# Moving four early stores of a hybrid encoder layer from ScalarE to SyncE, and loosening one TensorE wait on two tiles

## The chip, the core and the metric

The kernel runs on one core of a Trainium2 chip. Five instruction streams work side by side and meet only through semaphores: TensorE (PE, matmuls; its weight loads are listed apart as PEld), VectorE (DVE), ScalarE (ACT), GpSimd (POOL) and SyncE (SP), which here only issues DMAs. The metric is the device time of one execution in microseconds. Lower is better.

## The reference

One layer of a streaming encoder over 320 tokens (256 of a prompt, 64 of a running stream). A layer norm is followed by one wide projection, whose columns feed three token mixers and three gates; then come a merge and a mixture of 64 experts:

```python
u = x @ w_in
u_gate, u_gla, u_rwkv, u_ssm = _split(u, (N_GATE, GLA_PROJ, RWKV_PROJ, SSM_PROJ))
o_gla, s_gla = _gla_mixer(u_gla, ...)
o_rwkv, shift_new, s_rwkv = _rwkv7_mixer(u_rwkv, ...)
o_ssm, conv_new, s_ssm = _mamba2_mixer(u_ssm, ...)
merged = g[:, :, 0] * (o_gla @ gla_wo) + g[:, :, 1] * (o_rwkv @ rwkv_wo) + g[:, :, 2] * (o_ssm @ ssm_wo)
h = _layer_norm(DN_ALPHA * x + merged @ w_out, ln1_g, ln1_b)
h = _layer_norm(DN_ALPHA * h + _moe(h, ...), ln2_g, ln2_b)
```

The RWKV-7 mixer first mixes each projected row with the row before it (`us = u + (full[:, :-1] - u) * mu`). This study concerns the projection `x @ w_in` and that mixing.

## The kernel before

The projection is cut into 115 tiles of 128 columns. Tile n is computed for all 320 tokens, leaves PSUM, is worked on in SBUF and is stored to the DRAM tensor `projected` (`ut` in the code), from which the mixers later read their rows. Tiles 0 to 25 are the RWKV columns, tile 26 holds small leftovers, tiles 27 to 50 are columns of the convolution, and so on.

Three stretches of the program matter here, and each engine's work stands in the order in which it is written.

**The ring, tiles 0 to 3.** TensorE computes a tile with eight 128 by 320 matmuls (each is two instructions in the profile) into PSUM bank 6 (even tiles) or 7 (odd ones). Tiles 0 and 1 are done in parts (`first_part`), tiles 2 and 3 by `project_part` (L640). It counts `tile_done` up by one for each tile. ScalarE's `move` (L1307) waits for `tile_done`, copies the tile from PSUM to SBUF (`STG`) and counts `tile_moved`. VectorE's `shift` (L1724) mixes neighbouring rows into `CV` and counts `tile_mixed`. The store of `CV` to `projected` is issued by ScalarE at the end of `move` (L1330) after a wait for `tile_mixed`. `tile_moved` starts at 2, so TensorE's wait for `n + 1` at L645 means for tiles 2 and 3 that the tile two places back has left its bank.

**The pairs, tiles 4 to 27.** Twelve pairs of tiles are computed with seven products each (`project_pair`, L654) in banks 0 to 5. GpSimd forms the weight sums that they need (`weight_sums`), ScalarE keeps four products of each pair (`keep`, L1335) and later finishes both tiles (`paired_edges`, L1357), and VectorE combines (`quads`) and mixes (`paired_shift`). SyncE loads the weights (`paired`, L344, each load after a wait for `tile_done`) and issues the stores of these tiles (`paired_out`, L362, each after a wait for `tile_mixed`). The weights of pairs 0 and 1 go to buffers of their own, those of pairs 2 and 3 into the ring's weight buffers.

**The head, tiles 28 to 31, and after.** TensorE goes back to `project_part` in banks 6 and 7. After tile 29 it waits for the end of the phase on all four engines and for `rw_low`, and runs the small matmuls of `front_lora` (L743, the matmul at L750) and `front_norms` (L757), with which the RWKV recurrence over five chunks of 64 tokens starts. `rw_low` comes from ScalarE's `front_low` (L1379), which stands right behind the move of tile 28 in ScalarE's program. `move` also waits until the last store from the same one of the four SBUF buffers has landed:

```python
act.wait_ge(sem("tile_done"), n + 1)
act.wait_ge(sem(f"store_done{i}"), (m + 1) * 16)
```

With n = 28 this is m = 7 and i = 0: eight increments of 16, the last of which is that of tile 24's store.

Of the kernel before, what the change touches and what calls it, by code (L numbers as in the profile page):

```python
# [35 lines left out]
RING = 4  # L36
PRE = 28
# [36 lines left out]
def hybrid_layer(nc, io):  # L74

    ctx = ExitStack()
    with ctx:
        sems = {}

        def sem(name):  # L80
            if name not in sems:
                sems[name] = ctx.enter_context(nc.semaphore(name))
            return sems[name]
# [49 lines left out]
        def head(ap, h):  # L133

            return ap[64 * h:64 * h + 64]
# [5 lines left out]
        def bank(b, *shape, n=512):  # L141
            return shaped(PS[:, b, 0:n], *shape)
# [59 lines left out]
        def head_row(n):  # L202

            return n if n < 16 or n >= T_MISC else n + 8 if n < 18 else n - 2

        def pair_weights(p):

            return (EARLY, WR)[p // 2 % 2], 2 * (p % 2)
# [115 lines left out]
        def _(sp):  # L324
# [5 lines left out]
            def weights(m, i, first=False):  # L330

                n = m * RING + i
                if not first:
                    sp.wait_ge(sem("tile_done"), n - RING + 1)
                sp.dma_start(WR[:, i, :, :], io['w_in'][n, :, :, :]).then_inc(sem(f"weights_in{i}"), 16)
# [8 lines left out]
            def paired(p):  # L344

                ring, a = pair_weights(p)
                for k in range(2):
                    n = RING + 2 * p + k
                    if p > 1:
                        sp.wait_ge(sem("tile_done"), n - 2 * RING + 1)  # L350
                    landed = f"early_in_or_rows_in{a + k}" if ring is EARLY else f"weights_in{a + k}"
                    sp.dma_start(ring[:, a + k, :, :], io['w_in'][head_row(n), :, :, :]).then_inc(sem(landed), 16)
# [9 lines left out]
            def paired_out(p):  # L362

                for n in (RING + 2 * p, RING + 2 * p + 1):
                    i = n % RING
                    if n < T_MISC:
                        sp.wait_ge(sem("tile_mixed"), n + 1)
                        sp.dma_start(ut[head_row(n), :, :, HIST:CW], CV[:, i]).then_inc(sem(f"store_done{i}"), 16)
                    elif n < T_XBC:
                        sp.wait_ge(sem("tile_moved"), n + 3)  # L370
                        sp.dma_start(ut[n, :, :, :], STG[:, i, :, :]).then_inc(sem(f"store_done{i}"), 16)

            def stored(e):

                for i in range(RING):
                    sp.wait_ge(sem(f"store_done{i}"), 16 * ((e - 1 - i) // RING + 2))

            def first_rows(a, e, landed):

                sp.dma_start(USS[:, 0, a:e], ut[a:e, :, 0, HIST:CW].rearrange("t p w -> p t w")).then_inc(sem(landed), 16)  # L380

            for p in range(2, 4):
                paired(p)
            for p in range(PAIRS):
                if p + 4 < PAIRS:
                    paired(p + 4)
                if p + 2 >= PAIRS:
                    for n in range(RING + 2 * (p + 2), RING + 2 * (p + 2) + 2):
                        weights(n // RING, n % RING)
                if p > 0:  # L390
                    paired_out(p - 1)
                if p == 5:
                    stored(10)
                    first_rows(0, 10, "rw_us0")
                if p == 9:
                    stored(18)
                    first_rows(10, 16, "rw_us0")
                    first_rows(24, 26, "rw_us0")
# [238 lines left out]
        def _(pe):  # L637
            mm, turned = nc.tensor.matmul, nc.tensor.transpose

            def project_part(m, i, ks):  # L640

                n = m * RING + i
                if ks[0] == 0:
                    pe.wait_ge(sem(f"weights_in{i}"), (m + 1) * 16)
                    pe.wait_ge(sem("tile_moved"), n + 1)  # L645
                for k in ks:
                    last = mm(PS[:, 6 + i % 2, 0:NTOK], WR[:, i, k, :], H0T[:, k, :], start=(k == 0), stop=(k == KT - 1))  # L647
                if ks[-1] == KT - 1:
                    last.then_inc(sem("tile_done"), 1)

            def project(m, i):
                project_part(m, i, range(KT))
# [122 lines left out]
            def rwkv(c, ahead):  # L775

                def fill(f, ks=range(KT)):
                    project_part(c * (FILL // RING) + (N_RW + f) // RING, (N_RW + f) % RING, ks)
# [108 lines left out]
            def ssm(c):  # L887
                def fill(f, ks=range(KT)):
                    project_part(c * (FILL_S // RING) + (N_SSM + f) // RING, (N_SSM + f) % RING, ks)
# [232 lines left out]
            for t in range(TT3):  # L1122
                pe.wait_ge(sem("shared_free"), t + 1)
                for f in range(2):
                    for h in range(2):
                        out = PS[:, 4 + 2 * t + h, :] if t < 2 else head(PS, h)[:, 4 + h, :]
# [117 lines left out]
            n = NP - 1  # L1244
# [20 lines left out]
            with pe.If(more > 0):  # L1265
                pe.wait_ge(sem("added"), TT3)
                with pe.Fori(0, NP) as m:
                    for b in range(NBLK - 1):
                        n = m * (NBLK - 1) + (NP + b)
# [7 lines left out]
        def _(act):  # L1277
            def a_(out, in_, f, **kw):
                return nc.scalar.activation(out, in_, f, **kw)  # L1279
# [24 lines left out]
            for i in range(RING):  # L1304
                nc.scalar.sem_inc(sem(f"store_done{i}"), 16)

            def move(m, i):  # L1307

                n = m * RING + i
                mixed = isinstance(n, int) and T_XBC <= n < T_XBC + 24  # L1310
                act.wait_ge(sem("tile_done"), n + 1)
                act.wait_ge(sem(f"store_done{i}"), (m + 1) * 16)
                src = bank(6 + i % 2, NCH, L, n=NTOK)
                a_(STG[:, i, 1:NPC, 0:HIST], src[:, 0:NPC - 1, L - HIST:L], ACT.Copy)
                a_(STG[:, i, 0:NCH:NPC, 0:HIST], HISTS[:, n, :, :], ACT.Copy)
                a_(STG[:, i, :, HIST:CW], src, ACT.Copy)
                if mixed:
                    k = n - T_XBC
                    a_(CVO[:, :, k, :], src[:, NPC - 1:NCH, L - HIST:L], ACT.Copy)
                    if k >= RING:  # L1320
                        act.wait_ge(sem(f"conv_stored{i}"), k // RING * 16)
                    a_(CV[:, i], src, ACT.Identity, scale=VEC[:, V_CW + 72 + k:V_CW + 73 + k], bias=VEC[:, V_CB + k:V_CB + k + 1])
                elif isinstance(n, int) and n < T_MISC:
                    a_(SHO[:, :, n], src[:, NPC - 1:NCH, L - 1], ACT.Copy)
                act.drain().then_inc(sem("tile_moved"), 1)  # L1325
                if mixed:
                    return
                if isinstance(n, int) and n < T_MISC:
                    act.wait_ge(sem("tile_mixed"), n + 1)
                    act.dma_start(ut[n, :, :, HIST:CW], CV[:, i]).then_inc(sem(f"store_done{i}"), 16)  # L1330
                    return
                act.wait_ge(sem("tile_moved"), n + 3)
                act.dma_start(ut[n, :, :, :], STG[:, i, :, :]).then_inc(sem(f"store_done{i}"), 16)
# [28 lines left out]
                act.drain().then_inc(sem("tile_moved"), 2)  # L1362

            for n in range(RING):
                move(n // RING, n % RING)
            for p in range(PAIRS):
                X, Z, W = (quad_sum(3 * (p % 2) + x) for x in range(3))
                keep(p, 1, 0, X)
# [31 lines left out]
            def rwkv(c, late, ahead):  # L1400
                def fill(f):
                    move(c * (FILL // RING) + (N_RW + f) // RING, (N_RW + f) % RING)
# [39 lines left out]
            for n in range(PRE, N_RW):  # L1442
                move(n // RING, n % RING)
                if n == PRE:
                    front_low(0)
                if n == PRE + 1:
                    front_decay(0)
                if n == PRE + 2:
                    root(RN, "rw_ssc", 1, "rw_rn")
                    front_exp(0)  # L1450
# [171 lines left out]
            with act.If(more > 0):  # L1622
                with act.Fori(0, NP) as m:
                    for b in range(NBLK - 1):
                        n = m * (NBLK - 1) + (NP + b)
# [1099 lines left out]
```

## Time and profile before

| | |
|---|---|
| median of 3 runs | 1503.18 us |
| lowest, highest | 1500.32, 1503.73 us |
| profiled execution, its own time | 1503.54 us |
| its span, first to last instruction | 1501.7 us |
| mean granted TensorE clock | 0.993 |
| TensorE busy | 1449.1 us, 96% of the span |
| VectorE, ScalarE, GpSimd busy | 666.1, 407.0, 179.0 us |

Times in the rows are microseconds from the start of the span unless marked ns. "Idle before <-releaser" is how long an engine had nothing to do before a row, and what ended that. A matmul's end is modelled and reaches a little past the start of the next one. Granted clock 1.00 is 2.4 GHz and 0.50 is 1.2 GHz.

### The profile page before, as it was taken

How to read it: one execution, taken by the hardware profiler on the slowest of the kernel's cores; microseconds unless marked ns; L12 is line 12 of the kernel's file. 1: busy time of each engine (PE TensorE's matmuls, PEld its weight loads, DVE VectorE, ACT ScalarE, POOL GpSimd, SP SyncE). 2: the span in 40 equal slices, each digit the busy share in tenths (PEclk: the TensorE clock that was granted, in tenths of full speed). 3: DMA queues.
4: the chain of work that ended last, by engine and by line, in shares of the span. 5: the costliest groups of instructions: out<-in, count | busy, mean ns of one | idle time of the engine just before them, and what ended most of it. 6: DMA issues, size and time to landing. Idle time of an engine off the chain costs nothing.

```text
span 1501.7 us, 31845 instructions
## 1 busy us (share of the span) xinstructions
PE 1449.1 (96%) x13359; PEld 1032.1 (69%) x13359; DVE 666.1 (44%) x1258; ACT 407.0 (27%) x920; POOL 179.0 (12%) x155
## 2 busy tenths in 40 slices
PE   6999999999999999999999999999999999999995
PEld 5998667677776777767666765767576667676751
DVE  6345778875645777734541114522212111121227
ACT  2334534343323544435430101111111111111111
POOL 3682113122010000000000000000100000010000
PEclk9999999999999999999999999999999999999998
DMA  8587466463344444664577538699999999999984
GB/s 291 161 165 143 137 188 183 119 202 108 107 120 149 125 116 117 199 176 141 157 220 261 160 101 361 239 356 396 420 424 429 428 428 427 427 428 427 428 347 184
DMA packets 157037, 375.31 MB, mean 250 GB/s; under 512 B 101724, under 2 KB 110316, under 8 KB 139232
## 3 DMA queue, kind: packets, MB, share of 16 engines
q1 hardware_dynamic: 138304, 345.13, 64.7%
q0 software_dynamic: 6576, 16.48, 3.2%
q10 hardware_dynamic: 12016, 11.71, 2.3%
q8 instruction: 103, 1.69, 0.5%
q14 instruction: 38, 0.31, 0.1%
HBM read 327.14 MB, written 51.95 MB: 252 GB/s over the span
## 4 chain that ended last, share of the span: by engine, by line
PE 84%; DVE 6%; DMA 3%; DVEq 2%; issue 2%; ACT 1%; SPq 1%; ACTq 1%
PE PS L647 22%; PE PS L1176 15%; PE PS L1026 8%; PE PS L1195 7%; PE PS L1143 7%; PE PS L664 6%; PE PS L729 3%; DVE region L1637 2%; PE PS L1148 2%; PE PS L1064 2%; DVE region L1644 2%; PE PS L737 2%; DMA region<-projected 1%; PE PS L1159 1%; SPq L536 1%
## 5 line engine op out<-in xcount | busy, mean ns | idle before, releaser
L647 PE MATMUL PS<-h0T,region 128*128 128x320 f32 x1424 | 409.9, 440 | 4.6 <-ACTq L1325 2.3
L647 PEld LDWEIGHTS PS<-h0T,region 128*128 128x128 f32 x1424 | 265.6, 191 | 118.8 <-issue 18.2
L1279 ACT ACTIVATE region<-PS 128x320 f32<-128x320 f32 (+6 forms) x384 | 147.0, 394 | 654.8 <-PE PS L647 236.0
L1176 PE MATMUL PS<-region 128*64 128x512 f32 x1024 | 228.8, 592 | 0.0
L1176 PEld LDWEIGHTS PS<-region 128*64 128x64 f32 x1024 | 124.4, 137 | 92.2 <-issue 32.0
L1279 ACT ACTIVATE region<-region 128x256 f32<-128x256 f32 (+11 forms) x229 | 99.2, 463 | 157.6 <-DMA region<-projected 38.2
L1026 PE MATMUL PS<-region 128*128 128x320 f32 x512 | 138.6, 433 | 2.5 <-DMA region<-wo 2.4
L1637 DVE TENSOR_TENSOR region<-region 128x256 f32<-128x256 f32 (+10 forms) x188 | 116.0, 639 | 26.0 <-ACTq L1325 5.9
L1026 PEld LDWEIGHTS PS<-region 128*128 128x128 f32 x512 | 97.0, 190 | 43.6 <-issue 2.1
L1279 ACT ACT_TABLE_LOAD x80 | 102.6, 1283 | 72.5 <-DMA region<-projected 56.2
L1195 PE MATMUL PS<-region,history 128*64 128x512 f32 x512 | 119.7, 597 | 0.9 <-ACTq L1599 0.5
L1143 PEld LDWEIGHTS PS<-region,h 128*128 128x128 f32 x864 | 100.6, 192 | 22.3 <-issue 22.2
L2553 POOL DMA_INDIRECT expert_rows<-region,row_index x25 | 24.4, 977 | 722.6 <-DVEq L2332 722.6
L1143 PE MATMUL PS<-region,h 128*128 128x128 f32 x864 | 108.1, 278 | 0.3 <-issue 0.3
L1637 DVE TENSOR_TENSOR history<-region,PS 128x256 f32<-128x256 f32 x32 | 13.5, 421 | 196.4 <-ACTq L1594 196.3
L1644 DVE SCALAR_TENSOR_TENSOR region<-region,feature_vectors 128x320 f32<-128x320 f32 (+1 forms) x103 | 75.6, 734 | 54.8 <-ACTq L1362 41.0
L2304 DVE COPY region<-PS 128x512 f32<-128x512 f32 x32 | 22.1, 691 | 163.2 <-PE PS L1159 81.0
L1637 DVE TENSOR_TENSOR region<-PS,region 128x1024 f32<-128x1024 f32 (+3 forms) x49 | 38.2, 806 | 124.2 <-PE PS L1026 95.3
L1195 PEld LDWEIGHTS PS<-region,history 128*64 128x64 f32 x512 | 56.1, 137 | 38.4 <-issue 13.7
L1279 ACT ACTIVATE region<-PS,region 128x512 f32<-128x512 f32 x33 | 22.7, 687 | 157.9 <-PE PS L1195 157.8
L729 PEld LDWEIGHTS PS<-region 64*64 64x64 f32 x2720 | 49.3, 134 | 16.2 <-issue 11.0
L729 PE MATMUL PS<-region 64*64 64x64 f32 (+1 forms) x2720 | 55.3, 227 | 3.6 <-DVEq L1873 2.7
(221 smaller groups left out, 1443.0 us busy)
## 6 DMA issues: line engine op xcount, KB each, us to landing
region<-moe_w SPq DMA_DIRECT2D x64, 2048.0 KB, 17.7
region<-moe_w SPq DMA_DIRECT2D x64, 1024.0 KB, 15.1
region<-w_in SPq DMA_DIRECT2D x115, 512.0 KB, 5.6
region<-wo SPq DMA_DIRECT2D x32, 512.0 KB, 3.8
projected<-region ACTq DMA_DIRECT2D x64, 167.5 KB, 3.7
expert_rows<-region SPq DMA_DIRECT2D x20, 512.0 KB, 6.7
region<-expert_rows SPq DMA_DIRECT2D x5, 2048.0 KB, 13.4
region<-projected SPq DMA_DIRECT2D x10, 768.0 KB, 6.6
```

The source lines that it names most:

```text
L647: last = mm(PS[:, 6 + i % 2, 0:NTOK], WR[:, i, k, :], H0T[:, k, :], start=(k == 0), stop=(k == KT - 1))
L664: last = mm(out, lhs(k), rhs(k), start=start and k == 0, stop=k == KH - 1, skip_group_check=True)
L729: last = mm(head(out(j), 1 - x if across and j > 3 else x), head(lhs(j), x), head(rhs(j), x), **kw)
L737: last = mm(head(out(j), 1 - x if across and j > 3 else x), head(lhs(j), x), head(rhs(j), x), start=first and a == 0, stop=end, skip_group ...
L1026: last = mm(PS[:, b, 0:NTOK], WR[:, q, k, :], OT[:, 8 * q + k, :], start=(k == 0 and q < 3), stop=(k == KT - 1 and q != 2))
L1064: last = mm(PS[:, 2 * t + h, :], MG[:, k, t * 128:t * 128 + 128], WOUT[:, k, h * 512:h * 512 + 512], start=(k == 0), stop=(k == KT - 1))
L1143: last = mm(bank(h, 4, 128)[:, k], H0[:, t, (4 * h + k) * 128:(4 * h + k) * 128 + 128], OH[:, p, t, :], start=(h == 0 and k == 0 and t == ...
L1176: last = mm(PS[tiles(i), 2, :], XE[:, k, tiles(i)], W13[r][i][:, k * 512:k * 512 + 512], start=(k == 0), stop=(k == KT - 1))
L1195: last = mm(PS[tiles(i), 5 + h, :], HIDT[:, f, tiles(i)], W2[r][i][:, f * D + h * 512:f * D + h * 512 + 512], start=(f == 0), stop=(f == 1))
L1279: return nc.scalar.activation(out, in_, f, **kw)
L1637: return dve.tensor_tensor(out, a, b, op)
L1644: return dve.scalar_tensor_tensor(out=out, in0=a, scalar=s, in1=b, op0=op0, op1=op1)
```

## The change

It has two edits. The first takes the stores of tiles 0 to 3 out of ScalarE's `move` (with `out=False` it returns after counting `tile_moved`) and gives them to SyncE, as `paired_out(-2)` and `paired_out(-1)` behind the weight loads of pairs 2 and 3. They are the same transfers with the same wait for `tile_mixed`. The second edit alters the number that TensorE waits for before tiles 28 and 29: 6 (the two at the start and the moves of tiles 0 to 3, the last users of banks 6 and 7) in place of 29 and 30 (all the paired tiles finished by ScalarE).

```diff
@@ -381,6 +381,7 @@
 
             for p in range(2, 4):
                 paired(p)
+                paired_out(p - 4)
             for p in range(PAIRS):
                 if p + 4 < PAIRS:
                     paired(p + 4)
@@ -642,7 +643,7 @@
                 n = m * RING + i
                 if ks[0] == 0:
                     pe.wait_ge(sem(f"weights_in{i}"), (m + 1) * 16)
-                    pe.wait_ge(sem("tile_moved"), n + 1)
+                    pe.wait_ge(sem("tile_moved"), RING + 2 if n in (PRE, PRE + 1) else n + 1)
                 for k in ks:
                     last = mm(PS[:, 6 + i % 2, 0:NTOK], WR[:, i, k, :], H0T[:, k, :], start=(k == 0), stop=(k == KT - 1))
                 if ks[-1] == KT - 1:
@@ -1304,7 +1305,7 @@
             for i in range(RING):
                 nc.scalar.sem_inc(sem(f"store_done{i}"), 16)
 
-            def move(m, i):
+            def move(m, i, out=True):
 
                 n = m * RING + i
                 mixed = isinstance(n, int) and T_XBC <= n < T_XBC + 24
@@ -1323,7 +1324,7 @@
                 elif isinstance(n, int) and n < T_MISC:
                     a_(SHO[:, :, n], src[:, NPC - 1:NCH, L - 1], ACT.Copy)
                 act.drain().then_inc(sem("tile_moved"), 1)
-                if mixed:
+                if mixed or not out:
                     return
                 if isinstance(n, int) and n < T_MISC:
                     act.wait_ge(sem("tile_mixed"), n + 1)
@@ -1362,7 +1363,7 @@
                 act.drain().then_inc(sem("tile_moved"), 2)
 
             for n in range(RING):
-                move(n // RING, n % RING)
+                move(n // RING, n % RING, False)
             for p in range(PAIRS):
                 X, Z, W = (quad_sum(3 * (p % 2) + x) for x in range(3))
                 keep(p, 1, 0, X)
```

On ScalarE, at the ring, the program of before has this behind tile 0's copies (`region<-PS` rows read a tile out of PSUM, L1330 is the store):

```order
L1279 ACTIVATE region<-PS 128x2
L1330 DMA projected<-region 640x1x64 [waits tile_mixed]
L1279 ACTIVATE region<-PS 128x3x3 [waits store_done1,tile_done]
L1279 ACTIVATE region<-history 128x2x3
L1279 ACTIVATE region<-PS 128x5x64
```

In the changed program the same place (one line further down in the file) reads:

```order
L1280 ACTIVATE region<-PS 128x2
L1280 ACTIVATE region<-PS 128x3x3 [waits store_done1,tile_done]
L1280 ACTIVATE region<-history 128x2x3
L1280 ACTIVATE region<-PS 128x5x64
```

The DMA and its wait for VectorE no longer stand between the move of one tile and the move of the next. On SyncE, behind the loads of the start, the difference of the two programs is:

```order
-L352 DMA region<-w_in 128x1024 [waits tile_done] x8
+L352 DMA region<-w_in 128x1024 [waits tile_done] x2
+L368 DMA projected<-region 640x1x64 [waits tile_mixed] x2
+L352 DMA region<-w_in 128x1024 [waits tile_done] x2
+L368 DMA projected<-region 640x1x64 [waits tile_mixed] x2
+L352 DMA region<-w_in 128x1024 [waits tile_done] x4
```

Two stores now stand ahead of the weight loads of pair 3 (tiles 10 and 11) and two ahead of those of pair 4. TensorE's order of instructions is the same in both programs; only the number in its wait before tiles 28 and 29 differs.

## Rows read from the trace of the kernel before

**Rows 1.** Page, part 1: busy time, share of the span, instructions

```profile
PE 1449.1 (96%) x13359; PEld 1032.1 (69%) x13359; DVE 666.1 (44%) x1258; ACT 407.0 (27%) x920; POOL 179.0 (12%) x155
```

**Rows 2.** Timeline of TensorE, tile 2 to pair 0

```profile
26.05 4.47 PE L647 MATMUL PS<-h0T,region 128*128 128x320 f32 x16
32.81 6.23 PE L647 MATMUL PS<-h0T,region 128*128 128x320 f32 x16 [2.30 <-ACTq L1325]
38.88 1.25 PE L664 MATMUL PS<-h0T,region 128*128 128x160 f32 x8
39.97 1.25 PE L664 MATMUL PS<-region 128*128 128x160 f32 x8
42.33 1.35 PE L664 MATMUL PS<-region 128*128 128x160 f32 x8 [1.10 <-ACTq L1339]
```

**Rows 3.** Timeline of ScalarE, same stretch: moves, stores, first keep

```profile
31.21 0.68 ACTq L1330 DMA_DIRECT2D projected<-region  x1
31.98 0.18 ACT L1279 ACTIVATE region<-PS 128x9 f32<-128x9 f32 x1 [7.67 <-DVEq L1732]
...
39.09 0.18 ACT L1279 ACTIVATE region<-PS 128x9 f32<-128x9 f32 x1 [3.33 <-PE PS L647]
...
41.95 0.71 ACT L1279 ACTIVATE region<-PS 128x160 f32<-128x160 f32 x2 [2.20 <-PE PS L664]
```

**Rows 4.** Timeline of VectorE, same stretch: the mixing of tile 0

```profile
28.08 1.60 DVE L1637 TENSOR_TENSOR region<-region 128x320 f32<-128x320 f32 x1
29.77 1.38 DVE L1644 SCALAR_TENSOR_TENSOR region<-region,feature_vectors 128x320 f32<-128x320 f32 x1
```

**Rows 5.** Windows of tiles 2 and 3: PE, PEld, clock, DMA share, GB/s

```profile
26.05:30.52 4.47, 4.47 (x16) 2.85 (x16) 1.00 0.69 257
32.81:39.04 6.23, 6.23 (x16) 3.84 (x16) 0.73 0.45 106
```

**Rows 6.** Timeline of GpSimd: first weight sum of pair 3

```profile
56.31 1.27 POOL L2455 TENSOR_TENSOR region<-region 128x512 f32<-128x512 f32 x1 [0.23 <-issue]
```

**Rows 7.** Waits of TensorE, 26 to 145: in total, times, longest us

```profile
PE PS L664 <- ACTq L1339: 1.1, 1, 1.1
```

**Rows 8.** Timeline of TensorE, end of the pairs to `front_lora`

```profile
130.45 1.25 PE L664 MATMUL PS<-h0T,region 128*128 128x160 f32 x8
133.44 8.85 PE L647 MATMUL PS<-h0T,region 128*128 128x320 f32 x32 [1.74 <-ACTq L1362]
142.86 1.16 PE L750 MATMUL PS<-region 64*64 64x64 f32 x64 [0.57 <-ACTq L1385]
```

**Rows 9.** Timeline of ScalarE: move of tile 28 and `front_low`

```profile
138.07 0.18 ACT L1279 ACTIVATE region<-PS 128x9 f32<-128x9 f32 x1 [4.80 <-PE PS L647]
...
142.44 0.26 ACT L1279 ACTIVATE region<-region 128x64 f32<-128x64 f32 x1
```

**Rows 10.** SyncE's issue of tile 24's store, and DMA view: landings

```profile
129.61 0.57 SPq L368 DMA_DIRECT2D projected<-region  x1
region<-w_in SPq DMA_DIRECT2D x1, 512.0 KB, 5.9
projected<-region SPq DMA_DIRECT2D x1, 160.0 KB, 8.2
```

**Rows 11.** Timeline of TensorE: two later gaps

```profile
201.66 0.33 PE L737 MATMUL PS<-region 64*64 64x64 f32 x3 [1.75 <-issue]
...
265.70 1.30 PE L737 MATMUL PS<-region 64*64 64x64 f32 x23 [1.49 <-issue]
266.93 3.64 PE L647 MATMUL PS<-h0T,region 128*128 128x320 f32 x8
```

**Rows 12.** Windows after those gaps: all engines, clock, DMA, GB/s

```profile
266.00:269.40 3.40, 3.40 (x26) 2.50 (x22) 2.17 (x4) 3.23 (x8) 0.00 (x0) 0.50 0.94 303
201.66:206.00 4.34, 4.18 (x57) 3.10 (x59) 2.98 (x5) 4.09 (x10) 0.00 (x0) 1.00 0.81 255
133.50:142.30 8.80, 8.79 (x32) 5.91 (x32) 4.22 (x8) 4.12 (x9) 1.92 (x2) 1.00 0.72 116
```

## The prediction

> **What bounds the kernel now.** I read the page's busy shares first: TensorE works 1449.1 us of a 1501.7 us span [rows 1]. No other engine is near that, so a change can pay only where it closes a gap of TensorE or lets it run at a higher clock. Next I followed TensorE's timeline through the two places that the diff touches, and asked of each gap who ended it.
>
> At the ring, tile 2 runs from 26.05 for 4.47 us. Tile 3 starts at 32.81 after 2.30 us of nothing, released by ScalarE's `tile_moved` at L1325 [rows 2]. That is the move of tile 1, which begins only at 31.98. Ahead of it stands ScalarE's store of tile 0, issued at 31.21, and ahead of that a wait of 7.67 us that VectorE's `tile_mixed` ended [rows 3]: the mixing of tile 0 ran from 28.08 and ended at 29.77 + 1.38 = 31.15 [rows 4]. Tile 1 itself was finished when tile 2 began, at about 26.2. So ScalarE stood behind VectorE with a finished tile in PSUM. The same happens behind tile 3: its move begins at 39.09, again a mixing and a store follow, and the first keep of pair 0 can run only at 41.95 [rows 3]. TensorE waits for that keep before the third product, 1.10 us, until 42.33 [rows 2].
>
> A third loss lies inside tile 3. It takes 6.23 us where tile 2 took 4.47, at a mean granted clock of 0.73 against 1.00 [rows 5]: part of it ran at 1.2 GHz, shortly after the 2.30 us gap.
>
> At the head, TensorE stops at the end of pair 11 (130.45 + 1.25 = 131.70) and starts tile 28 at 133.44, 1.74 us later, released by ScalarE's L1362. Tiles 28 and 29 take 8.85 us together, and after a further 0.57 us `front_lora` starts at 142.86, released by ScalarE's `front_low` [rows 8].
>
> **First edit, the stores of tiles 0 to 3.** Removed from ScalarE: four waits for `tile_mixed` and four DMA issues (0.68 us for the first [rows 3]). ScalarE then moves tile 1 as soon as it is done, about 26.3, and needs what it needed before, from 31.98 to TensorE's start at 32.81, or 0.83 us. Bank 7 is free at about 27.1. TensorE asks for it at the end of tile 2. A modelled matmul end reaches past the next start by 0.16 us (tile 3 ends at 32.81 + 6.23 = 39.04 and the next product starts at 38.88 [rows 2]), so back to back a tile occupies 4.47 − 0.16 = 4.31 us. Tile 3 starts at 26.05 + 4.31 = 30.36, and free at 27.1 is 3.3 us early. At full clock it ends at 34.67, where pair 0 began at 38.88 before: 4.21 us won, of which 32.81 − 30.36 = 2.45 is the gap and 6.07 − 4.31 = 1.76 the clock.
>
> Then come two products of 39.97 − 38.88 = 1.09 us each, so the third could start at 34.67 + 2.18 = 36.85. It needs the keep of the first product, which ends at 34.67 + 1.25 = 35.92. ScalarE has moved tile 3 by then: the 34.8 at which it can start, plus the 0.66 us of the same four copies as at 39.09, gives about 35.5. The two keeps of 41.95 take 0.71 us, one of them about 0.35, and TensorE's row starts 0.38 after 41.95 began. The third product is released at 35.97 + 0.38 = 36.35, half a microsecond early. It starts at 36.85 in place of 42.33. **The term is 5.48 us**: 2.45 + 1.76 + 1.27.
>
> Added to SyncE: four issues of about 0.6 us, each behind a wait for VectorE. What stands behind them is the loads of pair 3 (tiles 10, 11) and of pair 4. VectorE mixes tile 1 right after tile 0: 31.15 + 1.60 + 1.38 = 34.2 if both instructions stay as slow as tile 0's [rows 4]. The load of tile 10, which could have gone at about 30.4, goes at about 34.9, and with the 5.9 us landing of such a load [rows 10] it is there at 40.8. GpSimd is the first to want pair 3: at 56.31 before [rows 6], 5.5 earlier after, 50.8. The cover is 10 us and the cost is zero; were it gone, each microsecond of lateness would be one of TensorE's. The stores of tiles 2 and 3 leave at about 36 and 37.3, ahead of loads that wait anyway for pair 0's fifth product. And between 26 and 145 us the view of waits has a single wait of a product (L664), the 1.10 us already counted [rows 7], so TensorE sets the pace through all twelve pairs and nothing there absorbs the gain.
>
> **Second edit, the wait of tiles 28 and 29.** Times here are those of before; all would lie 5.5 us earlier. TensorE can start tile 28 at 131.7 instead of 133.44, and is done with tile 29 about 1.8 us earlier, at 140.5. What comes next is `front_lora`, which waits for ScalarE. ScalarE's chain is the move of tile 28 (138.07), `front_low` with two table loads, its sigmoid at 142.44, and TensorE at 142.86 [rows 8, 9]: 4.79 us from the start of the move, all of it in one engine. So the gain is what that move gains. Tile 28 is now done at about 136.25. But the move has a second condition, the landing of tile 24's store from the same buffer. That store is issued at 129.61 and lands 8.2 us later, at 137.8 [rows 10]. The move started at 138.07, so this condition was met only 0.26 us before it was needed. **The term is 0.2 us** if the store lands as before; the lower bound is 0, and the upper is 1.74 + 0.1 if the store is down by 136.25. I take 0.2, because the store and the load in the same queue ahead of it (5.9 us [rows 10]) are issued at the same moments relative to the pairs as before. The rest of the 1.74 us is not saved: it goes in front of `front_lora`, where 0.57 becomes about 2.1 us.
>
> The Trainium skill has a page, "DMA: Bandwidth & Descriptors", whose section "Anatomy of one DMA" gives a DMA a fixed cost of about 2 us plus its bytes at 436 GB/s, measured on GpSimd's path. By that the estimate for this 160 KB store would be 2.4 us, down near 132, and the second term 1.8 instead of 0.2. The trace disagrees with 8.2 us, and I go by the trace.
>
> **Sum.** 1503.54 (the profiled execution's own time) − 5.48 − 0.2 = 1497.9. The median of the three runs lies 0.4 below that execution, and a new clock fall, below, would lie above. I say **1498.0**.
>
> **The rivals.**
>
> *A, the forecast: 1498.0.* Both terms as above, with no more clock falls later than before. Chance 0.42.
>
> *B, the gap that is made bigger costs a clock fall.* After the gap of 2.30 us the clock fell [rows 2, 5], and after that of 1.49 us before 265.70 too: 0.50 from 266.00 to 269.40 [rows 11, 12]. After 1.75 us (before 201.66) and after 1.74 us (before 133.44) it stayed at 1.00 [rows 8, 11, 12]. The new gap of 2.1 us lies nearer to 2.30. A fall cost 1.76 us within tile 3; the one at 266 stretched eight matmuls from 2.15 (half of 4.31) to 270.50 − 266.93, or 3.64 by its row less 0.07, so about 1.4 us. Here it would fall on `front_lora` and tile 30, whose moves ScalarE's next chain waits for. Time: 1497.9 + 1.2 to 1.7 = 1499.1 to 1499.6. Two gaps of four bore a fall, and part of one can pass while TensorE waits anyway. Chance 0.28.
>
> The Trainium skill, "TensorE: Matmul & The Clock Gate", section "What's actually happening", says that the slow clock is the resting state and that activity lifts it. That would make B the normal outcome of a gap this long. The rows say two times of four.
>
> *C, the store lands early enough, or the head gains otherwise.* If tile 24's store is down by 136.3 the second term is whole: 1503.54 − 5.5 − 1.8 = 1496.2. Against it stands the 8.2 us. Chance 0.09.
>
> *D, only the gaps are won.* The clock falls elsewhere in place of the fall in tile 3, or 2 to 3 us are given back in the recurrence: 1503.54 − 3.7 = 1499.8, to 1501. Chance 0.14.
>
> *E, no gain because the wait of tile 3 stays.* If `tile_moved` for tile 1 were late for another cause, the time stays near 1503.3. Nothing in the rows speaks for it: ScalarE is idle for 7.67 us there. Chance 0.04.
>
> *F, slower.* SyncE blocked behind the stores of tiles 0 to 3 delivers the weights of pairs 3 and 4 late, and TensorE waits in each pair. The cover computed above is 10 us for pair 3; it decides from a lateness of 10 us, and the kernel is slower than before only from 15.7 us, when the 5.7 gained are eaten. VectorE's mixing of tile 1 would have to end near 50. At 20 us of lateness: 1497.9 + 10 = 1508. Chance 0.03.
>
> **How the numbers follow.** A, B and C span 1496.2 to 1499.6. To leave out no more than 2 in 10 the range takes A, B and C whole with the scatter that the three runs show below their median, and the better part of D: **1496.0 to 1500.4**. What this kernel's measurement can tell from no change is 0.2%, 3.0 us, so faster means under 1500.2. A, B, C and half of D: 0.86. The other half of D and E: 0.11. F: 0.03.
>
> **What would show each step.** Right: TensorE's row of tile 3 follows tile 2 without idle time and takes 4.5 us at clock 1.00; the third product of pair 0 has no ScalarE wait and starts near 36.8; the last product of pair 11 near 125; tile 28 starts within 0.2 us of its end; ScalarE's move of tile 28 is released by a DMA on `projected`, not by TensorE; the gap before `front_lora` is about 2 us and `front_lora` starts near 137.2. Wrong: a TensorE gap in pair 3 or 4 released by `w_in` or by GpSimd; the move of tile 28 released by TensorE (C); a window at 0.50 behind `front_lora` (B). The prediction fails if a store on SyncE's queue lands so much later, or earlier, that the buffer waits move, or if the clock falls are placed anew in every run and outweigh the terms.

## The result, and the profile after

The first timing gave 1494.31 us median (1492.68 to 1495.74, four runs) against 1502.49 (1500.32 to 1503.73), a ratio of 0.9947 with a 95% interval of 0.993 to 0.9964. The interval leaves out 1, so the change is faster, as forecast, but the time is 3.7 us under the forecast of 1498.0 and outside its range of 1496.0 to 1500.4. Three more timings of the same kernel gave ratios of 0.9962, 0.9947 and 0.9964. Over all of them the change has a median of 1495.7 us (28 runs) and the kernel before one of 1502.5 (79 runs). By means the gain is 6.5 us, with a standard error of about 0.5.

The page of the changed kernel, part 1 (busy time, share, instructions), answers to [rows 1]:

```profile
PE 1447.2 (97%) x13359; PEld 1031.0 (69%) x13359; DVE 667.6 (45%) x1258; ACT 406.9 (27%) x920; POOL 179.6 (12%) x155
```

The span is 1493.9 us, 7.8 shorter. TensorE's busy time fell by only 1.9 us, about what the half clock had cost in tile 3, so the rest came out of its gaps. Its timeline at the ring answers to [rows 2]:

```profile
26.01 8.78 PE L648 MATMUL PS<-h0T,region 128*128 128x320 f32 x32
34.62 1.25 PE L665 MATMUL PS<-h0T,region 128*128 128x160 f32 x8
35.71 2.34 PE L665 MATMUL PS<-region 128*128 128x160 f32 x16
```

Tiles 2 and 3 are one row, 8.78 us for 32 matmuls. No bracket stands in front of anything: the gaps of 2.30 and 1.10 us are gone. The third product is within the 16 at 35.71 and starts at 36.80, where 36.85 was forecast. The windows view of that row (PE, PEld, DVE, ACT, POOL, clock, DMA share, GB/s) answers to [rows 5]:

```profile
26.01:34.79 8.78, 8.78 (x36) 6.25 (x35) 8.24 (x6) 1.33 (x8) 7.30 (x5) 1.00 0.48 170
```

ScalarE's timeline, against [rows 3], shows why. Each move now follows the tile that it reads, and the first keep follows the first product:

```profile
26.21 0.18 ACT L1280 ACTIVATE region<-PS 128x9 f32<-128x9 f32 x1 [1.94 <-PE PS L693]
...
34.82 0.18 ACT L1280 ACTIVATE region<-PS 128x9 f32<-128x9 f32 x1 [3.64 <-PE PS L648]
...
35.91 0.30 ACT L1280 ACTIVATE region<-PS 128x160 f32<-128x160 f32 x1 [0.42 <-PE PS L665]
```

VectorE is as late as before, later even (tile 1 is mixed at 34.26 + 0.55 = 34.81, where 34.2 was forecast), and it is now SyncE that waits for it. VectorE's mixing of tile 1, and SyncE's stores and loads:

```profile
31.72 2.46 DVE L1638 TENSOR_TENSOR region<-region 128x320 f32<-128x320 f32 x1
34.26 0.55 DVE L1645 SCALAR_TENSOR_TENSOR region<-region,feature_vectors 128x320 f32<-128x320 f32 x1
```

```profile
31.66 3.78 SPq L368 DMA_DIRECT2D projected<-region  x2
35.49 1.12 SPq L352 DMA_DIRECT2D region<-w_in  x2
36.65 1.51 SPq L368 DMA_DIRECT2D projected<-region  x2
39.44 1.08 SPq L352 DMA_DIRECT2D region<-w_in  x2
```

At the head, TensorE's timeline answers to [rows 8], ScalarE's to [rows 9]:

```profile
126.32 8.85 PE L648 MATMUL PS<-h0T,region 128*128 128x320 f32 x32 [0.25 <-issue]
136.56 1.16 PE L751 MATMUL PS<-region 64*64 64x64 f32 x64 [1.38 <-ACTq L1386]
```

```profile
131.76 0.18 ACT L1280 ACTIVATE region<-PS 128x9 f32<-128x9 f32 x1 [4.12 <-DMA projected<-region]
...
136.13 0.26 ACT L1280 ACTIVATE region<-region 128x64 f32<-128x64 f32 x1
```

Tile 28 starts 0.25 us after the pairs. But the move of tile 28 is released by a DMA on `projected`, no longer by TensorE, and 1.38 us of idle time stand before `front_lora`. The stall moved, as forecast. In the DMA view tile 24's store, issued at 123.98, took 7.7 us to land, after 8.2 in [rows 10].

Laid beside each other instruction by instruction, the two traces are 5.53 us apart at the third product of pair 0, 5.63 at the last product of pair 11, 6.30 at `front_lora`, and 7.8 at the end. So 1.5 us arose behind `front_lora`, where the kernels are the same code.

### The profile page after: what moved, and what is told of

Its sections match the earlier page's. It is cut to its first block, busy times and chain, and to the rows that moved or that the text cites. A ratio compares the mean times of both kernels' runs of the same rounds, so it can differ in the third digit from the quotient of the medians.

```text
span 1493.9 us, 31845 instructions
## 1 busy us (share of the span) xinstructions
PE 1447.2 (97%) x13359; PEld 1031.0 (69%) x13359; DVE 667.6 (45%) x1258; ACT 406.9 (27%) x920; POOL 179.6 (12%) x155
## 4 chain that ended last, share of the span: by engine, by line
PE 83%; DVE 6%; DMA 4%; DVEq 2%; issue 2%; ACT 1%; SPq 1%; ACTq 1%
PE PS L648 21%; PE PS L1177 15%; PE PS L1027 8%; PE PS L1196 7%; PE PS L1144 7%; PE PS L665 6%; PE PS L730 3%; PE PS L1149 2%; DVE region L1645 2%; PE PS L1065 2%; DVE region L1638 2%; PE PS L738 1%; DMA region<-w_in 1%; PE PS L1160 1%; PE PS L1185 1%
## 6 DMA issues: line engine op xcount, KB each, us to landing
region<-moe_w SPq DMA_DIRECT2D x64, 1024.0 KB, 16.1
```

## The experiments

**More profiles of the same two kernels.** These four carry no edit. They ask what an unchanged kernel does from one execution to the next.

> The kernel before, unchanged, for a second profile. Two theories of the 1.5 us that the change won behind front_lora. Scatter: the stretch from the start of front_lora to the end of the span (1358.8 us in the profile of before, 1357.3 in that of the change) is drawn anew in every execution, so this profile may show anything from 1356.5 to 1359.5. Systematic: it is 1358.8 again, within 0.4, whenever the stores are ScalarE's. The early part, up to front_lora at 142.9, is 142.9 within 0.3 under both.

> The changed kernel, unchanged, timed in five rounds. Scatter theory: ratio about 1 - 6.5/1503 = 0.9957, nearer to the 6.3 us that the profile shows up to front_lora than to the 8.2 us of the first medians; the stretch from front_lora on between 1356.5 and 1359.5. Systematic theory: ratio 0.9947 again, and the stretch 1357.3 within 0.4. The first part ends with front_lora at 136.6 under both, the move of tile 28 released by the landing of tile 24's store.

> The changed kernel a third time, on the same chip as the next three. In three profiles so far with the loosened wait, front_lora came 10.79, 11.49 and 11.55 us after the last product of the pairs, and 11.46 in all five profiles without it. Theory: the second edit wins what tile 24's store happens to leave, 0 to 0.7 us, and the rest of the scatter comes from clock falls behind front_lora, which are placed anew: 0 to 3 falls of some 1.7 us each. Expected: front_lora at 136.5 to 136.8, ratio to before 0.9955, within 0.001. Rival, that the first timing (0.9947) is the true size and something behind front_lora is shortened for good: 0.9947, and a stretch from front_lora to the end of at most 1357.5 us.

> The changed kernel, a fourth time. Scatter theory: ratio 0.9958 within 0.001, the stretch behind front_lora anywhere from 1355 to 1363. Shortening theory: ratio 0.9947 again and the stretch below 1357.5. Under both front_lora comes 10.3 to 11.5 us after the last product of the pairs.

Two further profiles of before had these expectations:

> The kernel before, a third profile. Scatter theory: front_lora at 142.9 within 0.3, one to three clock falls behind it, and a stretch from there to the end anywhere from 1356 to 1363.5 us (1358.9 and 1361.8 so far), overlapping the three of the change (1357.3, 1356.9, 1356.2). Shortening theory: above 1358.5.

> The kernel before, a fourth profile, as the third: scatter theory 1356 to 1363.5 us behind front_lora, shortening theory above 1358.5.

Measured, in order: 1506.57 us for the second profile of before; ratios of the change 0.9962 (0.9948 to 0.9976), 0.9947 (0.9932 to 0.9962) and 0.9964 (0.9951 to 0.9978); and 1501.80 and 1502.69 us for the last two of before. The four profiles of each, by the start of `front_lora`, the distance to it from the start of the last matmul of the pairs, and the stretch from it to the end of the span. A clock fall is a stretch at granted clock 0.50 between others at 1.00; the last 12.6 to 15.2 us of each span, which also run at 0.50, aren't counted:

| profile | `front_lora` | from last product | stretch behind | clock falls behind |
|---|---|---|---|---|
| before | 142.86 | 11.46 | 1358.9 | 1 |
| before_again | 142.86 | 11.46 | 1361.8 | 3 |
| before_third | 141.86 | 11.47 | 1358.2 | 1 |
| before_fourth | 142.74 | 11.47 | 1358.2 | 2 |
| after | 136.56 | 10.79 | 1357.3 | 1 |
| after_again | 136.73 | 11.49 | 1356.9 | 1 |
| after_third | 136.35 | 10.34 | 1356.2 | 1 |
| after_fourth | 137.08 | 11.18 | 1358.5 | 1 |

Up to `front_lora` the change wins 142.58 − 136.68 = 5.9 us on the mean. Behind it the two kernels overlap: two profiles of before have 1358.2 and one of the change 1358.5, where the shortening theory asked for above 1358.5 and below 1357.5. That theory is out, but mine had misses too: after_third came out at its rival's numbers (0.9947 and 1356.2), the 1361.8 of before_again lies outside both of its ranges, and before_third reached `front_lora` 1.0 us sooner than expected, since VectorE had tile 0 mixed at 30.06 instead of 31.15.

Does the change make the falls behind `front_lora` rarer? The table alone could suggest it, with 7 in the four profiles of before and 4 in the others. The runs' mean granted clocks say no: over the 75 runs of before that have one on record the mean is 0.9926, over the 28 of the change 0.9936. A fall of 3.4 us at half the clock lowers the mean of 1500 us by 0.0011 (an estimate from these numbers), so the difference of 0.0010 is one fall, the one in tile 3.

Over all 18 profiles of this study the stretch behind goes with the clock falls in it: the nine with none or one have a mean of 1357.0, the five with two 1358.3, the four with three 1362.5 (variants of the kernel are among them, so this is a trend and not a price). One of these four, the first edit alone, shows where it comes from: TensorE's timeline at the merge, then the windows (columns as above), once with the fall and once the same window numbers in the profile of the change.

```profile
797.53 6.80 PE L1027 MATMUL PS<-region 128*128 128x320 f32 x18 [1.96 <-DMA region<-wo]
798.20:801.70 3.50, 3.50 (x9) 2.19 (x8) 0.00 (x0) 0.50 (x1) 0.00 (x0) 0.53 1.00 308
```

```profile
796.47 3.77 PE L1027 MATMUL PS<-region 128*128 128x320 f32 x13 [0.98 <-DMA region<-wo]
798.20:801.70 3.50, 3.50 (x15) 2.47 (x14) 0.00 (x0) 0.00 (x0) 0.00 (x0) 1.00 1.03 273
```

The same wait for the same load is 1.96 us long in one execution, with half the clock behind it, and 0.98 in the other, without. Why the load came later isn't shown.

**Each edit alone.** The first edit is kept and the second undone, and the other way round:

```diff
-                    pe.wait_ge(sem("tile_moved"), RING + 2 if n in (PRE, PRE + 1) else n + 1)
+                    pe.wait_ge(sem("tile_moved"), n + 1)
```

> Only the first edit: SyncE issues the stores of tiles 0 to 3, the wait before tiles 28 and 29 as before. My theory: 5.5 us, ratio 0.9963; front_lora starts at 142.86 - 5.6 = 137.3; TensorE is idle 1.74 us before tile 28. Rival (second edit worth its whole 1.74 us): 8.2 - 1.8 = 6.4, and then the other single edit wins 1.8.

> Only the second edit: the loosened wait before tiles 28 and 29, stores as before. My theory: 0.2 to 0.7 us, ratio 0.9995 to 1, since the move of tile 28 waits for tile 24's store in place of TensorE; tile 28 starts 0.25 us after the pairs and the idle time reappears ahead of front_lora. Rival: 1.8 us, ratio 0.9988.

> The first edit alone once more, to be set against after_third on the same chip. Theory: the same time as after_third within 0.7 us (the second edit is worth 0 to 0.7). Rival (the second edit worth its whole 1.74): 1.8 us slower than after_third.

Measured: the first edit alone 0.9955 (0.9942 to 0.9969) and, again, 0.9962 (0.9948 to 0.9976), the second alone 0.999 (0.998 to 1.0). In its two profiles the first edit alone brings `front_lora` to 137.35 and 137.11, still 11.46 and 11.47 us behind the last product. With the second edit alone the distance is 11.55: that profile won nothing by it. So, up to `front_lora`, the first edit is nearly all of the change. The times do not settle what the second is worth. On one chip the first edit alone has a median 0.4 us below that of the change (1496.86 and 1497.22), on the other one 2.0 us above it (1497.09 and 1495.08), which is the rival's 1.8, and the second edit alone is 1.5 us under before.

**The first edit in halves.** SyncE takes the stores of tiles 0 and 1 (`n > 1` leaves 2 and 3 to ScalarE), or those of tiles 2 and 3; the second edit is undone in both.

```diff
-                paired_out(p - 4)
+                if p == 2:                                  # last_two: p == 3
+                    paired_out(p - 4)
...
-                move(n // RING, n % RING, False)
+                move(n // RING, n % RING, n > 1)            # last_two: n < 2
```

> SyncE issues the stores of tiles 0 and 1 only, ScalarE still those of tiles 2 and 3; the wait before tiles 28 and 29 as before. It takes apart the 5.5 us of the first edit. My theory: tile 3 follows tile 2 without a gap and at clock 1.00 (2.45 + 1.76 us), but the first keep of pair 0 still stands behind the store of tile 3 and costs 1.27: 4.2 us, ratio 0.9972. Rival, in which the fall of the clock is not the doing of the 2.30 us gap: a fall stays somewhere between 26 and 45, and only 2.5 us are won.

> SyncE issues the stores of tiles 2 and 3 only, ScalarE those of tiles 0 and 1. My theory: the 2.3 us gap before tile 3 and the half clock within tile 3 stay, only the wait of the third product goes: 1.27 us, ratio 0.9992. The rival expects more than 3 us, if the gap before tile 3 did not cause the fall of the clock.

Measured: first_two 0.9988 (0.9976 to 1.0001), 1.8 us instead of 4.2; last_two 0.9981 (0.9971 to 0.9992), 2.9 us instead of 1.27, with the pairs ending 1.0 us earlier than in the first profile of before. Its interval reaches down to 1.2 us; what else the 2.9 holds is open. For first_two, TensorE's, ScalarE's and again TensorE's rows:

```profile
26.09 8.78 PE L649 MATMUL PS<-h0T,region 128*128 128x320 f32 x32
34.70 1.25 PE L666 MATMUL PS<-h0T,region 128*128 128x160 f32 x8
...
36.08 0.67 ACTq L1332 DMA_DIRECT2D projected<-region  x1
36.85 0.18 ACT L1281 ACTIVATE region<-PS 128x9 f32<-128x9 f32 x1 [5.59 <-DVEq L1734]
...
38.76 0.58 ACTq L1332 DMA_DIRECT2D projected<-region  x1
...
39.83 1.62 PE L666 MATMUL PS<-region 128*128 128x160 f32 x8 [2.79 <-ACTq L1341]
...
41.24 2.34 PE L666 MATMUL PS<-h0T,region 128*128 128x160 f32 x8
```

Pair 0 starts 4.18 us early, just as forecast. But the stores of tiles 2 and 3 hold ScalarE until VectorE has mixed all four tiles, and VectorE did not get faster: the wait for the first keep grows from 1.10 to 2.79 us. And then the clock falls, at 40.8, and eight matmuls at 41.24 take 2.34 us instead of 1.25. A fall between 26 and 45 was the rival's sign; but it lies behind the new gap, and tile 3, where it used to be, ran at full clock. In last_two the gap before tile 3 is still there (2.77 us) and so is the slow tile 3 (6.24 us):

```profile
33.20 6.24 PE L649 MATMUL PS<-h0T,region 128*128 128x320 f32 x16 [2.77 <-ACTq L1327]
```

At the ring the fall of the clock goes with the long gap, wherever that is put. All seven profiles with a gap of 1.99 to 3.07 us there (the four of before, wait_only and the two halves) had a fall in it or at most 1.1 us behind it, and none of the eleven in which both gaps are closed had any fall before 190 us. But a gap of that length does not always bring one. In after_again TensorE is idle for 2.08 us before `front_lora`, and the window behind stays at 1.00:

```profile
136.73 1.16 PE L751 MATMUL PS<-region 64*64 64x64 f32 x64 [2.08 <-ACTq L1386]
136.70:146.00 9.30, 9.27 (x93) 6.67 (x94) 7.25 (x6) 4.95 (x14) 0.00 (x0) 1.00 1.23 260
```

**The cover of the loads on SyncE.** The four stores go ahead of the loads of pair 2 as well:

```diff
             for p in range(2, 4):
-                paired(p)
                 paired_out(p - 4)
+            for p in range(2, 4):
+                paired(p)
```

> The changed kernel with the four stores placed ahead of the weight loads of pair 2 too, so that SyncE issues the loads of tiles 8 to 11 only at about 37.5. It tests the cover that the prediction computed. Theory: they land at about 43.5 for pair 2, GpSimd starts its sums near 44 in place of 42.5, done at 49.6, and TensorE asks for them at 52: no cost, front_lora at 136.6. Rival (SyncE's queue is the tight place): TensorE shows a gap in pair 2 or 3 and front_lora comes 2 us or more later.

Measured: 0.9988 (0.9975 to 1.0002), `front_lora` at 139.71. I expected no cost, and up to `front_lora` it is 3 us; the median is 5.4 us above that of after_third on the same chip (1500.52 and 1495.08). GpSimd's rows, then TensorE's:

```profile
45.91 1.62 POOL L2457 TENSOR_TENSOR region<-region 128x512 f32<-128x512 f32 x1 [12.17 <-PE PS L666]
...
54.59 1.27 POOL L2457 TENSOR_TENSOR region<-region 128x512 f32<-128x512 f32 x1 [0.23 <-PE PS L666]
...
62.91 1.27 POOL L2457 TENSOR_TENSOR region<-region 128x512 f32<-128x512 f32 x1 [0.23 <-PE PS L666]
```

```profile
52.01 1.35 PE L666 MATMUL PS<-region 128*128 128x160 f32 x8 [0.71 <-POOLq L2463]
...
60.34 1.35 PE L666 MATMUL PS<-region 128*128 128x160 f32 x8 [0.46 <-ACTq L1341]
...
68.66 1.35 PE L666 MATMUL PS<-region 128*128 128x160 f32 x8 [0.46 <-ACTq L1341]
```

I looked at the first sum that comes late and not at those behind it. GpSimd needs 62.91 − 54.59 = 8.32 us for a pair as long as it also does part of the layer norm's rows, and TensorE needs 7.6. In the change's own profile GpSimd has the sums of pair 2 ready 4.1 us before TensorE's third product uses them (47.89 and 52.01), and those of pair 7 only 0.7 us before (89.32 and 90.04): it loses about 0.7 us of its lead in each pair. Begun 3.3 us late (45.91 instead of 42.57), it has none left, and TensorE takes GpSimd's pace until pair 7. The wait is booked once to GpSimd and then to ScalarE's keep, but the last sum of pair 3 ends at 58.89 + 1.26 = 60.15, right before the product at 60.34, and the pitch of TensorE's rows is 8.32.

**The head.** Two ways to take away what the second edit ran into. `front_low` ahead of the move of tile 28:

```diff
+            front_low(0)
             for n in range(PRE, N_RW):
                 move(n // RING, n % RING)
-                if n == PRE:
-                    front_low(0)
```

> The changed kernel, with ScalarE's front_low of chunk 0 placed ahead of the move of tile 28. What bounds the head now by my theory is ScalarE's chain move of tile 28, table loads, front_low, started by the landing of tile 24's store. With front_low first, front_lora can start when tile 29 is done: at 126.3 + 8.7 = 135.0 in place of 136.56, so 1.4 us faster than the change, ratio to before 0.9945 if the change is 0.9954. Rival: front_norms and VectorE's chain need the convolution of tile 28 first, which is no earlier (or 0.3 us later, behind the table loads), so that nothing is won: ratio as that of the change.

and SyncE's stores of the last two passes ahead of their loads:

```diff
+                if p > 0 and p + 2 >= PAIRS:
+                    paired_out(p - 1)
                 if p + 2 >= PAIRS:
                     for n in range(RING + 2 * (p + 2), RING + 2 * (p + 2) + 2):
                         weights(n // RING, n % RING)
-                if p > 0:
+                if p > 0 and p + 2 < PAIRS:
                     paired_out(p - 1)
```

> The changed kernel, with the stores of tiles 22 to 25 issued ahead of SyncE's weight loads of tiles 28 to 31 in the last two passes of the loop. My theory, that the landing of tile 24's store behind 1 MB of loads sets the move of tile 28: the store lands at least 1.2 us sooner, the move is released by TensorE at about 130.7 in place of 131.76, front_lora starts about 1.0 us sooner, ratio 0.0007 lower than that of the change. Rival: the store's landing is set by its own 640 small packets and not by the loads ahead, and nothing moves.

Measured: 0.9947 (0.9933 to 0.9961) and 0.9946 (0.9932 to 0.996), each on top of the change. The distance from the last product to `front_lora` is 9.33 us in the first and 9.98 in the second, after 10.3 to 11.5 in the change. The times show no gain: the change was not timed on that chip, and its own four ratios run from 0.9947 to 0.9964. In stores_ahead the move of tile 28 is released by TensorE again:

```profile
130.78 0.18 ACT L1282 ACTIVATE region<-PS 128x9 f32<-128x9 f32 x1 [3.31 <-PE PS L650]
...
135.57 1.16 PE L753 MATMUL PS<-region 64*64 64x64 f32 x64 [0.57 <-ACTq L1388]
```

The DMA view gives tile 24's store 6.2 us to land, in place of 7.7 behind the loads, and it is issued 0.6 us sooner relative to the pairs. So its landing was what bound the move. Both together:

> The changed kernel with both head variants together: front_low ahead of the move of tile 28, and the stores of tiles 22 to 25 ahead of the weight loads of tiles 28 to 31. Theory: front_lora starts right behind tile 29, 9.4 us after the last product of the pairs began, as in low_first, and VectorE's convolution of tile 28 no longer waits for the late store, so that the scores of chunk 0 come 0.2 us sooner than in low_first. Ratio to before about 0.0012 lower than after_third. Rival, that the recurrence absorbs it: the ratio of after_third.

> The changed kernel with front_low ahead of tile 28's move and the stores ahead of the loads, a second time, as the best version so far. Theory: front_lora 9.34 us after the last product of the pairs, ratio 0.0012 below that of after_fourth, within 0.001.

```profile
125.44 8.85 PE L650 MATMUL PS<-h0T,region 128*128 128x320 f32 x32 [0.25 <-issue]
134.22 1.16 PE L753 MATMUL PS<-region 64*64 64x64 f32 x64
```

`front_lora` follows tile 29 without a bracket. Measured: 0.9939 (0.9923 to 0.9956) and 0.9944 (0.9924 to 0.9963), with medians of 1493.52 and 1493.74 us where the change had 1495.08 and 1496.74 on the same chips. That is the best version found, 1.6 and 3.0 us below the change; intervals of that width can't settle the size, and the profiles put it at 1.0 to 2.1 us up to `front_lora`.

## Why the prediction was right or wrong

**The first edit: right in mechanism and size.** Forecast 5.48 us, of which gap, clock and keep each had a row. In the profile the third product of pair 0 came 5.53 us earlier, on the mean of four and four profiles 5.3. From the start of tile 2 to that product it is 10.8 us in all four profiles of the change and 16.1 to 16.8 in those of before, so 5.3 to 6.0 us. The halves show that the three parts don't add up when they are taken singly: the first half alone would have won 4.2 by my sum and 0.8 are left at the end of the pairs, since the remaining stores grew into a longer gap with a clock fall of its own.

**The second edit: right that the gap only moves.** Forecast 0.2 us, with bounds of 0 and 1.84. By the distance from the last product to `front_lora` (11.46 without it) it won 0.67, 0, 1.12 and 0.28 in the four profiles, 0.5 on the mean, and nothing in the profile where it stood alone. The term hangs on when one store lands, and that differs by a microsecond between executions; 0.2 was at the lower end. Rival B, a clock fall behind the bigger gap, never came. The gap before `front_lora` was 1.38, 2.08, 0.94 and 1.77 us in the four profiles of the change and 2.15 in wait_only, as long as the 2.1 forecast when the store landed late, and still there was no fall, where the 1.99 us gap at the ring of before_third had one. So B was rightly no more than a rival, but what tells the gaps with a fall from those without is not shown.

**The failed steps are the sum's base and its range.** "1503.54 (the profiled execution's own time) − 5.48 − 0.2 = 1497.9" takes one execution for the kernel. 79 runs of before have a median of 1502.5, so that base was 1.0 us too high, and the 0.1 that I rounded up went the same way. The gain over all runs is 1502.5 − 1495.7 = 6.8 us by medians, 1.1 more than the 5.7 forecast, of which up to `front_lora` 0.2 is shown (5.9 against 5.7). The first four timings of the change then lay 1.4 below the median of its 28, whose standard deviation is 2.1: four runs can do that by chance. 1.0 + 0.1 + 1.1 + 1.4 are the 3.7 us, within rounding. The range took its scatter from three runs that lie within 3.4 us; the 79 of before reach from 1499.1 to 1508.4.

Behind both stands one thing that I saw in the rows and did not carry through: two of four long gaps had a clock fall and two did not, so the falls behind `front_lora` are a matter of the single execution. I let that widen the range only at the top. It moves a single profile by some 5 us (1357.0 to 1362.5) and belonged on both sides: a range down to about 1494 would have held the result. That scatter is also the cause of the remaining 0.9 us is likely but not shown. The number of falls behind `front_lora` is the same on the mean in both kernels, as the clocks of the runs say, so it is not that; but 6.5 us by means, with a standard error of 0.5, can't be told from the 5.9 that the profiles show.

**The cover of SyncE's loads: right for the change, reasoned one step short.** TensorE had no wait in the pairs. The 10 us were read off the first consumer of pair 3, and for that load they stand: GpSimd is busy with pair 2 until then. What is missing is how little lies behind them. "TensorE sets the pace through all twelve pairs" holds with a lead of GpSimd that shrinks to 0.7 us at pair 7, since GpSimd is slower than TensorE over these pairs. loads_late delayed pair 2 as well, where GpSimd has no such busy time ahead, and 3.3 us of lateness reached TensorE.

## What to carry to other kernels

An engine that must free a buffer for others should not stand behind another engine's result: give the issue of the store to a queue that has nothing to do but wait. When a loosened wait shows a second condition met only 0.3 us before it was needed, look at that one first, here the landing of a store behind two big loads, for the gap will only move there. Slack read off one consumer in a loop is not slack if that consumer is slower than the loop, and a forecast of a few microseconds should start from many runs of the kernel and not from its one profiled execution.

## What the runs showed of the hardware

From the ring to the last 12.6 to 15.2 us of the span, the granted clock fell to 1.2 GHz for 3.4 us each time. In unchanged code it fell in some executions and not in others: 1 to 3 times behind `front_lora` in the eight profiles of the two kernels, 0 to 3 times in all 18. The length of the gap does not settle it: 1.49 us before 265.70 had a fall behind it [rows 11, 12], 2.08 us before `front_lora` in after_again had none, nor had the longest outside the ring, 2.59 us before 195.22 in stores_ahead.

VectorE's first mixing instruction on a 128x320 tile took 0.49 us while GpSimd was idle, and 1.0 to 2.5 us when it began while GpSimd was at work. A store of 160 KB in 640 pieces took 7.2 to 8.4 us to land behind two loads of 512 KB on SyncE's queue, and 6.2 to 7.4 us ahead of them (stores_ahead, both_again, both_heads).
